# Constant matmuls into an unread PSUM bank, in attention, at dispatch and at combine

## The edit

A helper multiplies the identity with a broadcast constant, 128x128 by 512 float32 columns, into a PSUM bank that nobody reads. It is called once per attention item after the first modulated one (item 6 on in layer 0, item 3 on in layer 1: 18 and 9 calls), six times ahead of the wait in `route`, 5 (layer 0) and 11 (layer 1) times ahead of the first slot tile in `experts`, and twelve times in `combine`, behind the wait on the overflow branch.

```diff
+            def keep_busy(bank, count):
+
+                for _ in range(count):
+                    T.matmul(ps[:, bank, :], ident[:, :], ones_mean[:, :].rearrange("p (a n) -> p a n", a=1).to_broadcast([P, 4, P]),
+                             start=True, stop=True)
+
...
                 for i in range(len(items)):
                     if i + 2 < len(items):
                         scores(i + 2)
+                    if i > MODULATE_AT[l][0]:
+                        keep_busy(7, 1)
                     turn(i)
...
             def route(l):
 
+                keep_busy(3, 6)
                 pe.wait_ge(s_group, l + 1)
...
                 pe.wait_ge(s_flags, l + 1)
+                keep_busy(3, (5, 11)[l])
                 turn_half(0, 0, 1, turn_half(0, 0, 0, (2, 2 * N_GROUPS * l) if l else None))
...
             def combine(l):
 
                 pe.wait_ge(s_over_sb, 5 * sum(OVER_BLOCKS[:l + 1]))
+                keep_busy(3, 12)
                 pe.wait_ge(s_y, PER * N_GROUPS * (l + 1))
```

## What the kernel has to compute

```python
for l in range(DEPTH):                                  # DEPTH = 2
    need_ctx = l < DEPTH - 1
    h_l = modulate(rmsnorm(x, norm1_w[l]), sh1, sc1)
    h_c = modulate(rmsnorm(xc, norm1_w[l]), csh1, csc1)
    # conv module | two-way retention (6 heads) | latent attention (6 heads), then w_out
    o_c, o_l = mixing_sublayer(h_c, h_l, ...)
    x = x + g1 * o_l
    h_l = modulate(rmsnorm(x, norm2_w[l]), sh2, sc2)
    x = x + g2 * grouped_moe(h_l, ...)                  # 16 experts in 4 groups, top 2 in one group
    if need_ctx:
        xc = xc + cg1 * o_c
        h_c = modulate(rmsnorm(xc, norm2_w[l]), csh2, csc2)
        xc = xc + cg2 * grouped_moe(h_c, ...)
return rmsnorm(x, final_norm_w)

def mla_attend(qn, qr, kn, kr, v):
    s = jnp.einsum("bqhd,bkhd->bhqk", qn, kn) + jnp.einsum("bqhd,bkd->bhqk", qr, kr)
    p = jax.nn.softmax(s.astype(jnp.float32) * MLA_SCALE, axis=-1).astype(v.dtype)
    return jnp.einsum("bhqk,bkhd->bqhd", p, v)
```

## Baseline

| | |
|---|---|
| median of 3 runs | 1131.81 us (1130.88 to 1142.58) |
| the profiled execution | 1137.27 us, span 1135.4 us |
| TensorE matmul busy | 944.7 us, 83% of the span |
| VectorE, ScalarE, GpSimd busy | 32%, 19%, 10% |
| mean granted TensorE clock | 0.906 of full |
| HBM traffic | 216 GB/s over the span |

### One profiled run, no edit

One profiled execution on the slowest core, in us unless ns is written; L12 is line 12 of the kernel. 1 busy time (PEld: TensorE's weight loads), 2 busy tenths in 40 slices (PEclk: granted clock), 3 DMA queues, 4 the chain that ended last, 5 costly groups with the idle time before them and its releaser, 6 DMA issues. The chain is left out here.

```text
span 1135.4 us, 10792 instructions
## 1 busy us (share of the span) xinstructions
PE 944.7 (83%) x4074; PEld 460.1 (41%) x4074; DVE 363.1 (32%) x740; ACT 217.2 (19%) x464; POOL 109.2 (10%) x198
## 2 busy tenths in 40 slices
PE   3799998877889897699988959998877964888773
PEld 0455555454443354233333326665433441333231
DVE  1510178246642235111111126038245241211012
ACT  0210212336430110001101113022443010010001
POOL 1100000004400002100000021011004002000001
PEclk9899999778999996799989979998969965899997
DMA  8922579000752646768989672235009475579993
GB/s 308 370 75 74 181 304 394 23 1 1 260 204 97 219 152 266 286 229 307 364 296 414 259 275 97 103 134 201 1 7 361 170 277 223 198 281 340 413 381 130
DMA packets 84706, 246.21 MB, mean 217 GB/s; under 512 B 6768, under 2 KB 17648, under 8 KB 80288
## 3 DMA queue, kind: packets, MB, share of 16 engines
q1 hardware_dynamic: 72688, 203.21, 48.5%
q0 software_dynamic: 8064, 29.36, 6.9%
q10 hardware_dynamic: 3888, 12.72, 2.8%
HBM read 213.30 MB, written 31.98 MB: 216 GB/s over the span
## 5 line engine op out<-in xcount | busy, mean ns | idle before, releaser
L744 PE MATMUL ps<-wring,hT_buf 128*128 128x384 f32 (+3 forms) x576 | 176.8, 467 | 0.0
L1102 PE MATMUL ps<-wring,hT_buf 128*64 128x512 f32 x352 | 162.5, 624 | 3.6 <-DMA mla_buf<-in_moe_w_up 3.1
L744 PEld LDWEIGHTS ps<-wring,hT_buf 128*128 128x128 f32 x576 | 107.2, 192 | 68.0 <-issue 5.8
L1102 PE MATMUL ps<-dec_buf,hT_buf 128*64 128x512 f32 x192 | 95.1, 643 | 7.0 <-DMA wring<-in_moe_w_up 3.9
L2058 DVE COPY hT_buf<-ps 128x512 f32<-128x512 f32 x48 | 33.2, 691 | 152.1 <-PE ps L1078 149.6
L1102 PE MATMUL ps<-mla_buf,hT_buf 128*64 128x512 f32 x176 | 81.1, 599 | 0.4 <-issue 0.4
L684 PE MATMUL ps<-wring,c_pad 128*32 128x512 f32 x384 | 53.7, 685 | 25.2 <-DMA wring<-in_ada_w 25.2
L1078 PE MATMUL ps<-ident,tokens 128*128 128x128 f32 x192 | 36.9, 319 | 38.8 <-DMA tokens<-slots 17.6
L1798 DVE SCALAR_TENSOR_TENSOR work<-work,conv_vec 128x512 f32<-128x512 f32 (+1 forms) x120 | 63.8, 610 | 0.0
L1022 PE MATMUL ps<-wring,hT_buf 128*128 128x512 f32 x144 | 63.8, 592 | 0.0
L1102 PEld LDWEIGHTS ps<-wring,hT_buf 128*64 128x64 f32 x352 | 44.7, 142 | 44.2 <-issue 41.2
(11 more groups left out here) (229 smaller groups left out, 1167.1 us busy)
## 6 DMA issues: line engine op xcount, KB each, us to landing
wring<-in_ada_w SPq DMA_DIRECT2D x24, 2048.0 KB, 9.0
tokens<-slots POOLq DMA_DIRECT2D x32, 512.0 KB, 5.2
wring<-in_moe_w_down SPq DMA_DIRECT2D x15, 1024.0 KB, 13.9
wring<-in_moe_w_gate SPq DMA_DIRECT2D x28, 512.0 KB, 8.5
wring<-in_moe_w_up SPq DMA_DIRECT2D x28, 512.0 KB, 9.6
tail_buf<-in_moe_w_down SPq DMA_DIRECT2D x14, 1024.0 KB, 14.4
wring<-in_w_in SPq DMA_DIRECT2D x8, 1536.0 KB, 12.5
slots<-work ACTq DMA_DIRECT2D x24, 512.0 KB, 7.2
```

Of the source, the lines that this page charges most:

```text
L744: last = T.matmul(ps[:, 4 + j % 2, cols], hT[:, k, tok(t)], w[:, k, cols], start=(k == 0), stop=(k == KD - 1))
L1102: last = T.matmul(ps[half, i % 2, :].rearrange("p (u n) -> p u n", u=2), slot_hT[:, v, kk, half], gu_of(l, pair, e)[:, :, kk, :], start=(k ...
```

## Measured

Change in run time: +0.55%.

| | before | after |
|---|---|---|
| median of 20 runs each | 1137.33 us (1130.88 to 1143.26) | 1143.01 us (1134.92 to 1152.91) |
| ratio | | 1.0055, 95% interval 1.0032 to 1.0077 |

About 6 us slower. The profiled execution of after took 1152.91 us, 10 us above its median, and that of before 1137.27 us. It is the only one of the twenty that lies over 1.5% above the fastest, so the two spans aren't subtracted here; stretches of the trace are, and what they show is set beside a second trace of the same kernel (1145.18 us) and those of the experiments. The ratios are estimated from the runs together with their intervals and can differ from the quotient of the two medians by up to 0.2%.

A forecast was written before the change was run, and what follows sets the result against it. TensorE, together with the waits ahead of it, was taken to bound these places. The terms 7 + 0 - 6.5 + 8 gave 8.5 us slower, 1140 us, with a range of 1125 to 1152.

The forecast's parts named there:

- four terms: Attention 7 us slower, route 0, experts 6.5 us faster, combine 8 us slower.
- the twelve calls ahead of combine: In combine, calls take 12 to 13 us, overrun by 6 to 7 us; net 4 us slower per layer, 8 in all.
- The size for layer 1: Combine in layer 1: net 4 us slower, the same as in layer 0.
- The price of a call: Each added call on TensorE takes 0.86 us at full clock, about 1.7 us at half clock.
- Attention: Attention loops of both layers: two thirds of the calls' time hidden in waits, 7 us slower.
- Route: In route, six calls overrun the wait by one or two us, given back in rank matmuls: 0.
- First experts: Before the first slot tile, calls fill the wait; full clock saves 3 and 3.5 us, carried on: 6.5 us faster.

The follow-up runs named there:

- the change again: The whole change run once more beside the kernel before on one chip: 1142.25 us, ratio 1.0067 (1.0036 to 1.0098).

## Afterwards

### Why the prediction was right, and where it was not

The forecast was 8.5 us slower, 1140 us, from four terms. The kernel got 5.7 us slower by the medians of the first series (ratio 1.0055, 1.0032 to 1.0077) and 7.7 us in a second one (ratio 1.0067, 1.0036 to 1.0098). The 1140 us stood on the 1131.8 us of three runs; twenty runs gave 1137.3 us for the kernel before, so the measured 1143.0 us is above the forecast although the loss was smaller than forecast.

**The main cause: the twelve calls ahead of combine.** They start late, behind TensorE's branch on the overflow flag, and end after the fetched rows have arrived. With them alone taken out of the change, the kernel took 1132.1 us against 1142.3 us on the same chip, and the kernel before took 1134.6 us. With them alone added to the kernel before it took 1140.4 us against 1134.4 us. The two kernels of the first pair also agree in the length of TensorE's long branches inside the expert stage, so those don't make the difference (15.0 us together in the change, 15.5 us without these calls). The forecast had said 8 us. The mechanism was as forecast in layer 0: TensorE comes out of the overflow branch 6.0 to 6.5 us after its last expert matmul, the calls start there at half clock and last 12 to 13.5 us, while without them the wait for the fetched rows ends 12 to 13 us after the last expert matmul. In layer 0 the way from the last expert matmul to the last gate matmul grew from 28.6 us (mean of four traces) to 32.8 (mean of three). Doubled to 24, the calls made it 43.2 us: in layer 0 each further call costs its full 0.86 us.

**The size for layer 1 was off.** The forecast gave layer 1 the same 4 us. Three traces with the calls have 21.4, 19.8 and 22.8 us, four without 18.4 to 21.2 us: by the means 1.4 us more. The calls began there 2.4 us (two traces) and 3.7 us after the last expert matmul, not 6. TensorE's own branch took only 0.3 and 0.4 us in the first two, and what it waited for was ScalarE coming out of its own branch; in the third TensorE's took 2.6 us. In one of them the clock hadn't fallen yet, so that all calls ran at 1.00 (10.4 us). The two layers make 5.6 us in the stretches by the means, and 7.7 us in the two traces of the pair that differs by 10 us (31.7 against 27.8 us and 22.8 against 19.0); what is beyond that wasn't located.

**The price of a call, 0.86 us at full clock, held:** the twelve calls of layer 1 that all ran at full clock took 10.4 us.

**Attention: right on the spot, wrong at the end.** The forecast hid two thirds of the calls' 23 us and put the rest, 7 us, into the sum. The loop of layer 0 grew from 62.6 us (mean of four traces) to 70.5 us (four traces), the waits for the softmax of 4.8 us were gone, and layer 1 stayed within 1 us by the means. But with only these calls the kernel took 1135.3 us against 1134.4 us, ratio 0.9991 (0.9967 to 1.0015). The step that failed is that a longer loop makes a longer kernel. Some of the time came back behind the loop: from the first hidden tile of layer 0 to its last expert matmul the four traces with these calls took 163.7 us on average (164.6 with these calls alone), the four without them 166.4. In the four without, one compare-and-branch of TensorE in this stretch took 5.9 to 6.3 us, TensorE stood idle for 2.7 to 3.0 us behind it and the clock fell to half for 3.4 to 6.8 us. With these calls the same branch took 2.2 us (these calls alone) or 0.42 us (three traces), and TensorE had no such idle time. Why it got shorter was not isolated. These 2.7 us are a third of the 7.9 us by which the loop grew; where the rest of them went wasn't located.

**Route: 0, as forecast.** Six calls delayed the count matmuls by a little over 1 us, and the count and rank matmuls then ran in 1.9 us instead of 3.6 us in layer 0.

**First experts: 6.5 us forecast, 5.7 us found.** From the first slot tile to the first hidden tile, layer 0 took 25.8 us (mean of four traces) against 28.6, layer 1 26.2 against 29.0. Here the calls fill a wait that ends right behind them. What was won was carried on: behind it, with these calls alone, the way from the first hidden tile to the last expert matmul stayed at 166.0 us in layer 0 (166.5 before) and 126.6 us in layer 1 (127.5 before). With the calls of route and experts alone the kernel took 1127.7 us against 1134.4 us, ratio 0.9927 (0.9887 to 0.9967).

So the sum was right in sign and near in size, but not in every term, and its nearness is in part luck: attention alone cost nothing measurable at the end instead of 7 us, the calls ahead of combine cost 6 us alone and 10 us within the change instead of 8, and less of the gain at the first experts reached the end within the change than alone. The three parts measured alone add up to about 0 us by the medians (+0.9, +6.1 and -6.6), not to the 5.7 to 7.7 us of the whole.

**What stays open.** The parts don't add up. The calls in attention alone gave a ratio of 0.9991 and those of route and experts alone 0.9927; together that should be 0.992, and the kernel with both (the change without the calls ahead of combine) had 0.9987 (0.9960 to 1.0013). By the medians the gap is smaller: 5.7 us faster were to be expected and 2.5 us were measured. One place of it is seen. In layer 1 the way from the first hidden tile to the last expert matmul was 131.3 to 132.5 us in the three traces with both kinds of calls and 126.3 to 131.5 us in the other five. The granted clock in it was 0.92 to 0.94 in those three and in the one trace with 131.5 us, and 0.97 to 1.00 in the other four, so part of the gain is given back there at half clock. Whether the change makes the clock fall there or chance does isn't shown with one trace of each kernel. TensorE's branches in this stretch differ too: their three long ones make 9.7 and 9.8 us together with either kind of calls alone, 14.5 to 15.1 us with both, and 14.6 us before.

### What to carry to other kernels

A call that keeps the clock up is paid for in TensorE's own order: count from when the sequencer really reaches it, not from the last matmul, and let the calls end before the wait does. In `route` and ahead of the experts that was so and 0.7% was won; behind a branch that cost 6 us in layer 0 it was not, and the change lost all that and more. Look at the branches too when instructions are added: one of them took 6.3 us before and 0.42 us after, though nothing was changed at it; why isn't shown. Judge such calls by the stretch between two fixed events, since higher busy time and a higher mean clock came here with a slower kernel.

### What the runs showed of the hardware

The branch: between the last expert matmul and the first call behind the overflow branch TensorE stood idle for 6.40, 6.53, 6.17 and 6.04 us in layer 0, and for 2.35, 2.35, 2.34 and 3.73 us in layer 1 (after, the calls ahead of combine alone, twice those calls, the change again). The compare-and-branch itself took 5.0 to 5.9 us there in layer 0 in all eight traces and 0.2 to 3.2 us in layer 1; ScalarE's, on the same flag, took 0.05 us in the kernel before. Over all branches of TensorE the records run from 0.07 to 6.40 us. The part "Control Flow Timing" of "Advanced Engine Details and Errata" in the Trainium skill puts a compare-and-branch at about 108 ns; the long ones here are far above that, and the measurement decides. The DMA queues of the kernel before from 650 to 668 us (packets, MB, share) have this row:

```profile
q8 instruction: 3, 0.05, 1.1%
```

So instructions were loaded in this stretch; the trace doesn't say for which engine, and that the long branches wait for such loads isn't shown.

The clock after the calls: in layer 1 of after TensorE was busy without a gap from 948.6 to 960.0 and never idle for more than 0.85 us from there on, yet it did only eight short transposes up to 963.8, and the first expert matmuls then ran at 0.50 until 969. In each layer three of the four traces with these calls kept 1.00 over the first 8 us from the first slot tile (layer 0 lost it in the change without the calls ahead of combine, 0.79). Filling the long wait mostly kept the clock here, but not always, where sparse work followed it. "TensorE: Matmul & The Clock Gate" of the Trainium skill, in "The HAM clock gate", says that the clock gate gave only two levels in the kernels measured there; the windows agree, with 0.50 and 1.00 in stretches of one level and values between, as 0.86, where the clock changed inside the window.

The spread: the kernel before took 1123.6 to 1143.7 us in 25 runs on one chip, 1.8%, and the same stretch differs by 2 to 5 us from trace to trace. Even the way from the start to the first scores, which no call precedes, took 258.1 to 265.5 us in the eight traces. Effects of 0.5% needed 12 runs or more a side and the stretches.
